# An expert stream with one unit outside its ring, half refills for three steps, and reordered first-pair work

### What is the reference?

```python
def reference(x, p, ...):
    h = x
    h = h + mixer_block(h, mix_norm, w_in, b_forget, w_branch, w_merge_gate, b_merge_gate, w_out)
    h = h + moe_block(rms_norm(h, ffn_norm), w_router, b_router, w_gate_up, b_gate_up, w_down, b_down)
    ple_gate = jax.nn.sigmoid(rms_norm(h, ple_norm) @ w_ple_gate)
    h = h + ple_gate * (p @ w_ple_proj)
    return rms_norm(h, final_norm)

# moe_block, for each expert e and the rows xb of the tokens that chose it:
    gu = xb @ w_gate_up[e] + b_gate_up[e]            # 1024 -> 2048
    glu = jnp.minimum(gu[:, ::2], 7.0)
    lin = jnp.clip(gu[:, 1::2], -7.0, 7.0)
    act = glu * jax.nn.sigmoid(1.702 * glu) * (lin + 1.0)
    y = act @ w_down[e] + b_down[e]                  # 1024 -> 1024
    # times the routing weight of the token, summed over its 4 experts
```

### What does the change do?

One unit, gu of pair 0, step 2, second expert (`OUTSIDE`), leaves the ring. It gets a place of its own, half of it in `fr_t` ("branches") and half in `gates_t[:, 2048:4096]`, and is loaded after unit 7. All later units move one place up in the ring. For three steps (gu 0 and dn 0 of pair 0, gu 0 of pair 1) TensorE signals after half of the step as well, and the first halves of the two units that take their places are loaded at that signal, the second halves at the end of the step. The gather of pair 1, into banks 0 and 1, moves ahead of the activation transposes and the down of pair 0, and `save_gathered(1)` with it. `begin_output` moves between the two dn steps of pair 0: it now only adds the down bias, as eight products of 32 rows by 256 columns, from a bias laid out in four groups of 32 partitions (in `small`, which grows from 780 to 924 columns) and routing weights repeated four times. `h` is added in pair 1, after its gu steps, by four products (`add_rows`).

```diff
+OUTSIDE = ("gu", 0, 2, 1)
+STREAM.remove(OUTSIDE)
 PLACE = {unit: u for u, unit in enumerate(STREAM)}
 N_UNITS = len(STREAM)
+HALF = [("gu", 0, 0), ("dn", 0, 0), ("gu", 1, 0)]
+SPLIT = [PLACE[kind, p, step, h] + RING for kind, p, step in HALF for h in range(2)]
...
-        bdown = fr_t[:, 1024:2048]
+        outside = [fr_t[:, :], gates_t[:, 2048:4096]]
...
+                if (kind, p, step, half) == OUTSIDE:
+                    eng.wait_ge(ld_outside, 32)
+                    continue
                 u = PLACE[kind, p, step, half]
                 fills = [v for v in range(u % RING, u + 1, RING) if STREAM[v][0] != "proj"]
-                eng.wait_ge(ld_unit[u % RING], 16 * len(fills))
+                loads = sum(2 if v in SPLIT else 1 for v in fills)
+                eng.wait_ge(ld_unit[u % RING], 16 * loads)
...
+            def load_half(u, s):
+
+                c = slice(2048 * s, 2048 * (s + 1))
+                sp.dma_start(ring[u % RING][:, c], rows_of_unit(*STREAM[u])[:, c]).then_inc(ld_unit[u % RING], 16)
...
-            sp.wait_ge(s_zero, 4)
-            sp.dma_start(bdown[0:E, :], a["b_down"][0]).then_inc(ld["b_down"], 16)
+            for n in range(4):
+                sp.dma_start(bdown[E * n:E * (n + 1), :], a["b_down"][0][:, 256 * n:256 * (n + 1)]).then_inc(ld["b_down"], 16)
             unit_ready(sp, "out4")
             for u in range(6, 8):
                 load_unit(u)
 
+            sp.wait_ge(ssq_made, TT + 4)
+            sp.dma_start(outside[0], rows_of_unit(*OUTSIDE)[:, 0:2048]).then_inc(ld_outside, 16)
+            unit_ready(sp, "rl1")
+            sp.dma_start(outside[1], rows_of_unit(*OUTSIDE)[:, 2048:4096]).then_inc(ld_outside, 16)
...
+                if u in SPLIT:
+                    if half_of(u - RING) == 0:
+                        sp.wait_ge(half_used, HALF.index(STREAM[u - RING][0:3]) + 1)
+                        for v in (u, u + 1):
+                            load_half(v, 0)
+                        for v in (u, u + 1):
+                            ring_used(sp, v - RING)
+                            load_half(v, 1)
...
-            unit_ready(pool, "pr7")
-            nc.gpsimd.memset(bdown, 0.0).then_inc(s_zero, 1)
...
+                if p == 0:
+                    save_gathered(1, (0, 1))
...
-                if p + 1 < PAIRS:
+                if 0 < p < PAIRS - 1:
...
-            link(v.memset(small[:, 0:2 * P], 0.0))
             link(v.tensor_tensor(wr, ew, ngt.unsqueeze(2).to_broadcast([P, TT, E]), ALU.mult))
-            v.tensor_copy(wp[:, :, 0:E], wr).then_inc(w_made, 1)
+            v.tensor_copy(wp.rearrange("p t (g e) -> p t g e", g=4),
+                          wr.unsqueeze(2).to_broadcast([P, TT, 4, E])).then_inc(w_made, 1)
...
+                def rows_at(m, j, half):
+                    if ("gu", p, m, half) == OUTSIDE:
+                        return outside[j]
+                    return slot_of("gu", p, m, half)[:, 2 * FF * j:2 * FF * (j + 1)]
+
                 def piece(n, m, j):
                     for half, c in enumerate(AB):
-                        w = slot_of("gu", p, m, half)
-                        last = mm(bank[4 + n][c, :], xg[:, ROWS * m + j, c], w[:, 2 * FF * j + CHUNK * n:2 * FF * j + CHUNK * (n + 1)],
+                        w = rows_at(m, j, half)
+                        last = mm(bank[4 + n][c, :], xg[:, ROWS * m + j, c], w[:, CHUNK * n:CHUNK * (n + 1)],
...
+                            if ("gu", p, m) in HALF and j == 0:
+                                last.then_inc(half_used, 1)
...
+                        if p == 0:
+                            begin_output()
...
+                        if ("dn", p, q) in HALF and (j, n) == (1, DN - 1):
+                            last.then_inc(half_used, 1)
...
-                pe.wait_ge(ld["b_down"], 16)
+                pe.wait_ge(ld["b_down"], 64)
+                for i in range(2):
+                    if i:
+                        pe.wait_ge(down_bias, i)
+                    for n in range(4):
+                        if n < 2:
+                            pe.wait_ge(xg_saved, 2 + n + 1)
+                        g = 2 * (n % 2) + i
+                        r = slice(E * g, E * (g + 1))
+                        last = mm(bank[n][:, 256 * i:256 * (i + 1)], combT[r, tok(n // 2)], bdown[r, :],
+                                  start=(i == 0), stop=False, skip_group_check=True)
+                    last.then_inc(down_bias, 1)
+
+            def add_rows():
+
                 for n in range(4):
-                    t, c = n // 2, slice(512 * (n % 2), 512 * (n % 2 + 1))
-                    mm(bank[n][:, :], ident, h[:, t, c], start=True, stop=False, skip_group_check=True)
-                    mm(bank[n][:, :], combT[:, tok(t)], bdown[:, c], start=False, stop=False, skip_group_check=True)
+                    mm(bank[n][:, :], ident, h[:, n // 2, 512 * (n % 2):512 * (n % 2 + 1)], start=False, stop=False, skip_group_check=True)
...
+                if p == 1:
+                    add_rows()
                 if p:
                     scatter_pair(p - 1)
                 else:
-                    begin_output()
+                    pe.wait_ge(wt_saved, 1)
+                    pe.wait_ge(hot_made, 2)
+                    gather(gather_done, (0, 1), by_rows)
```

More of the change, by code:

```diff
@@ L227, in build @@
         bgu = sb("b_gate_up", CHUNK)
-        small = sb("small", 780)
+        small = sb("small", 924)
         jobs_i = sb("jobs_i", 16, I32)
@@ L243, in slot_of @@
         def slot_of(kind, p, step=0, half=0):
+            assert (kind, p, step, half) != OUTSIDE
             return ring[PLACE[kind, p, step, half] % RING]
@@ L263, in cut @@
             return small[:, taken[0] - n:taken[0]]
[L265 to L286, removed]
         def region(t, start):
@@ L296, in region @@
             return take
+        lf = cut(2 * P).rearrange("p (t n) -> p t n", t=TT)
+        wp = lf
+        bdown = cut(D // 4)
+        before = region(bdown, 0)
+        gmix = before(KT)
+        bfb = before(FOX_HEADS)
+        bmgT = before(16)
+        brb = cut(E)
+        wrout = cut(KT * E).rearrange("p (k n) -> p k n", k=KT)
+        zff = before(16).rearrange("p (t n) -> p t n", t=TT)
+        aff = before(16).rearrange("p (t n) -> p t n", t=TT)
+        ssq = cut(2)
+        ssq_half = cut(8)
+        rstd = cut(2)
+        newton = cut(2)
+        mx = before(16)
+        sums = before(16)
+        m8 = cut(16).rearrange("p (t n) -> p t n", t=TT)
+        nmax = cut(2)
+        ngt = cut(2)
+        gple = cut(KT)
+        gffn = cut(KT)
+        jobf = cut(16)
+        m4 = jobf.rearrange("p (t n) -> p t n", t=TT)
         s3 = region(slot[3], 0)
@@ L400, in build @@
         jobs_made = sem("jobs_made")
+        down_bias = sem("down_bias_half_added")
+        ld_outside, half_used = sem("outside_unit_loaded"), sem("unit_half_used")
         ld_unit = [sem(f"unit_loaded{n}") for n in range(RING)]
@@ L512, in load_unit, with rows_of_unit, half_of @@
                 sp.dma_start(ring[u % RING], rows_of).then_inc(ld_unit[u % RING], 16)
+            def rows_of_unit(kind, p, step, half):
+                return (gu_runs if kind == "gu" else dn_runs)[2 * p + half][:, step]
+            def half_of(u):
+                return STREAM[u][3]
+            def load_half(u, s):
+                c = slice(2048 * s, 2048 * (s + 1))
+                sp.dma_start(ring[u % RING][:, c], rows_of_unit(*STREAM[u])[:, c]).then_inc(ld_unit[u % RING], 16)
             def load_fine(u, s):
```

### Where does the old version spend its time?

How to read it: one execution, slowest core, us unless ns; L and a number is a source line. 1 busy time by engine, 2 the same in 40 slices (tenths; PEclk the granted TensorE clock), 3 DMA queues, 4 the chain that set the end, 5 groups by cost and what they waited for, 6 DMA issues and landing times.

```text
span 1193.0 us, 12301 instructions
## 1 busy us (share of the span) xinstructions
PE 1128.0 (95%) x5322; PEld 548.9 (46%) x5322; DVE 276.3 (23%) x736; ACT 107.2 (9%) x229; POOL 2.4 (0%) x9
## 2 busy tenths in 40 slices
PE   8999999999999999989898989898989799999997
PEld 7868886734343433434242424243434234434344
DVE  3114212332512121303030303030212021313124
ACT  1014410200000000000000000000000010000012
POOL 0000000000000000000000000000000000000000
PEclk9999999999999999999999999999999999999999
DMA  9833349379999999999999999999999999999971
GB/s 346 322 141 141 141 165 402 139 319 426 427 428 428 426 428 426 428 428 427 427 428 428 427 427 429 427 427 428 428 426 428 426 425 428 425 428 427 416 325 37
DMA packets 44984, 443.16 MB, mean 371 GB/s; under 512 B 5320, under 2 KB 9952, under 8 KB 19456
## 3 DMA queue, kind: packets, MB, share of 16 engines
q1 hardware_dynamic: 44592, 442.05, 88.5%
q10 hardware_dynamic: 304, 0.28, 0.1%
q0 software_dynamic: 32, 0.01, 0.0%
HBM read 441.28 MB, written 1.05 MB: 371 GB/s over the span
## 4 chain that ended last, share of the span: by engine, by line
PE 60%; DMA 35%; SPq 3%; ACT 1%; issue 1%; DVE 0%; DVEq 0%
DMA slot<-in_w_gate_up 26%; PE bank L1498 18%; PE bank L1577 12%; PE bank L1230 12%; DMA down_slot<-in_w_gate_up 7%; PE bank L1476 5%; SPq L525 3%; PE bank L1668 2%; PE bank L1367 2%; DMA slot<-in_w_down 2%; PE bank L1437 1%; PE bank L1238 1%; ACT gates L613 1%; PE bank L1445 1%; DMA slot<-in_w_in 1%
## 5 line engine op out<-in xcount | busy, mean ns | idle before, releaser
L1498 PE MATMUL bank<-slot,gates 128*64 128x512 f32 x1664 | 388.1, 607 | 32.5 <-DMA slot<-in_w_gate_up 31.4
L1498 PEld LDWEIGHTS bank<-slot,gates 128*64 128x64 f32 x1664 | 129.6, 140 | 278.2 <-issue 275.9
L1577 PE MATMUL bank<-slot,gates 128*64 128x512 f32 x800 | 193.0, 599 | 3.9 <-ACT gates L613 3.6
L1015 DVE TENSOR_SCALAR xnT<-bank 128x256 f32<-128x256 f32 x64 | 27.1, 424 | 388.6 <-PE bank L1498 387.9
L1577 PEld LDWEIGHTS bank<-slot,gates 128*64 128x64 f32 x800 | 64.4, 138 | 104.6 <-issue 103.4
L1498 PE MATMUL bank<-down_slot,gates 128*64 128x512 f32 x384 | 100.4, 602 | 8.0 <-DMA down_slot<-in_w_gate_up 8.0
L719 ACT ACTIVATE xnT<-xnT 128x256 f32<-128x256 f32 x64 | 26.7, 417 | 781.3 <-DVE xnT L1015 781.3
L1230 PE MATMUL bank<-xnT,slot 128*128 128x256 f32 x384 | 83.5, 379 | 0.0
L1230 PEld LDWEIGHTS bank<-xnT,slot 128*128 128x128 f32 x384 | 72.8, 190 | 10.3 <-issue 0.5
L1577 PE MATMUL bank<-down_slot,gates 128*64 128x512 f32 x224 | 63.7, 595 | 1.2 <-ACT gates L613 1.2
L1437 PEld LDWEIGHTS bank<-xnT,h 128*128 128x128 f32 x480 | 57.8, 196 | 11.8 <-issue 11.8
(11 more groups left out here) (219 smaller groups left out, 646.6 us busy)
## 6 DMA issues: line engine op xcount, KB each, us to landing
slot<-in_w_gate_up SPq DMA_DIRECT2D x101, 2048.0 KB, 35.4
slot<-in_w_down SPq DMA_DIRECT2D x47, 2048.0 KB, 33.7
down_slot<-in_w_gate_up SPq DMA_DIRECT2D x23, 2048.0 KB, 35.2
down_slot<-in_w_down SPq DMA_DIRECT2D x13, 2048.0 KB, 34.0
slot<-in_w_merge_gate SPq DMA_DIRECT2D x2, 4096.0 KB, 14.1
slot<-in_w_gate_up SPq DMA_DIRECT2D x6, 1024.0 KB, 33.0
slot<-in_w_down SPq DMA_DIRECT2D x6, 1024.0 KB, 22.3
slot<-in_w_in SPq DMA_DIRECT2D x2, 2048.0 KB, 15.6
```

The costliest lines, as they stand in the source:

```text
L1015: v.tensor_scalar(glu[b], psum[:, 0:CHUNK:2], LIMIT, None, ALU.min).then_inc(clip_sem, 1)
L1498: last = mm(bank[4 + n][c, :], xg[:, ROWS * m + j, c], w[:, 2 * FF * j + CHUNK * n:2 * FF * j + CHUNK * (n + 1)], start=False, stop=(m == ...
L1577: last = mm(bank[6 + n][c, :], actT[:, 4 * q + j, c], slot_of("dn", p, q, half)[:, D * j + CHUNK * n:D * j + CHUNK * (n + 1)], start=(q == ...
```

### How fast was the old version?

| | before |
|---|---|
| time, median of 3 runs | 1195.15 us (1194.99 to 1195.21) |
| the profiled execution: its own time / its span | 1194.83 us / 1193.0 us |
| PE busy, share of span | 1128.0 us, 95% |
| DVE / ACT busy | 276.3 us / 107.2 us |
| HBM read | 441.28 MB, 371 GB/s over the span |
| DMA, q1's share of 16 engines' span | 88.5% |
| chain that ended last: PE / DMA / SPq | 60% / 35% / 3% |

### What was expected?

The expert weight stream, full at 427 GB/s up to the last w_down load, was taken to bound the kernel. 1195.15 - 7.6 + 1.7 gave 1189.3 us, stated as 1189.5 us, range 1187.3 to 1192.2 us.

### Faster or slower?

Change in run time: -0.38%.

The kernel takes 1191.26 us (median of 6 runs, 1189.68 to 1192.12) against 1195.08 us for the kernel before (6 runs): ratio 0.9962, interval 0.9952 to 0.9972. It is faster by 0.4%, and inside the forecast range of 1187.3 to 1192.2 us. The profiled execution took 1189.77 us with a span of 1187.8 us, against 1194.83 and 1193.0 us.

What follows compares the result with a forecast made beforehand.

Steps and rivals of the forecast that it cites:

- The hole closes, minus 7.6 us: At 239 to 247 us, outside unit and half-signal refill keep the stream flowing: minus 7.6 us.
- A new hole behind pair 0's second down step, plus 1.7 us: Step ends near 287.8 us, refill flows near 290 us, the earlier stream is there at 288.3 us: plus 1.7 us.
- the forecast that they cost nothing there: Adding h in pair 1 costs TensorE 4 us, which later idle time takes up.
- The sum: Whole kernel: 1195.15 - 7.6 + 1.7, or 1189.3 us, stated as 1189.5 us.
- The rival that was named as the strongest way to a slower kernel: Pair 0: TensorE waits on DVE for gathered rows or bias, releases fall 10 us back: 1198 us; slower by over 0.2%: 0.04.
- The delay of 2.2 us in the prediction: Ring refills: data flow about 2.2 us after the step or half step of TensorE that releases their place.

### Why was the prediction right, and where its sum was off?

**The main cause.** The expert weights stream at 427 GB/s up to the last load, on which the end of the kernel waits. Before the change that stream stood nearly still from 239 to 247 us (252, 29 and 347 GB/s in three stretches of 5 us), because the ring was full: no load was issued between 228.2 us and the end of TensorE's first expert step, at 244.9 us. After the change the three stretches are at 418, 429 and 421 GB/s, as one unit has a place outside the ring and the first refill is issued at half of that step. Counted from 229 to 349 us, lost streaming time fell from 7.8 to 2.3 us, that is by 5.5 us, and the last weights landed 5.2 us earlier (1143.4 for 1148.6 us). Over eight profiles of seven kernels the span less that lost time stays between 1185.2 and 1186.4 us; two of these spans are taken less 2.0 and 2.1 us by which their stream started late.

**"The hole closes, minus 7.6 us": right.** The outside unit fills it up to the half signal: its refill was issued at 241.64 us, where 241.2 us was forecast. The Trainium skill, in "Perfetto Trace Analysis", section "DMA Optimizations", says that splitting transfers may let some start sooner, and that the whole may end sooner if the DMA engines are generally idle. The trace agrees for the start of the first refill, where the issue moved from 244.9 to 241.6 us; the stream's engines stood idle in this hole, and are full behind it. With whole refills in place of the half ones the kernel took 1192.78 us, 0.7 us over the change run beside it (1192.07 us) and 1.8 to 2.2 us in the profiled spans.

**"A new hole behind pair 0's second down step, plus 1.7 us": right in place, and right in size in part by luck.** It is 1.5 us at 286 to 291 us. But the bias was put at 1.5 us and takes 2.33 us, so that the release came at 288.6 us and not at 287.8 us, which alone would have made the hole 2.5 us. The stream came there later as well: by an estimate from the release, the 2.2 us of delay and the hole, near 289.2 us where 288.3 us was forecast. The two errors of about 0.8 us cancelled. Leaving the bias out brought the release to 286.3 us and closed the hole, for 0.6 us of span. That release is what the change is now sensitive to: with the four products that add `h` (3.70 us) put back into pair 0, the span, less the 2.0 us by which the stream of that profile started late, was 3.7 us longer and the median 1194.82 us, 2.8 us over the change run beside it and nearly that of the kernel before. In pair 1 the same products leave no hole: the stream behind them runs at 423 to 426 GB/s. So the forecast that they cost nothing there is borne out.

**The parts don't add.** The outside unit alone, with whole refills and the work in its old order, gave 0.6 us by the medians and 1.4 us in the spans less the late start, though it brings 4.9 us of streaming into a 7.6 us hole: two later releases held the stream again. The half refills and the new order without the outside unit gave 0.8 and 1.5 us. Together they gave 3.8 and 5.2 us. Each part alone is worth little because another release, behind it or ahead of it, still sets the place of the stream.

**The sum.** Forecast was 1189.3 us, 5.9 us under the kernel before; the median came out 2.0 us higher. About 0.8 us of that are the terms: the profiled executions, which start alike, took 1194.83 and 1189.77 us, 5.1 us, and lost streaming fell by 5.5 us; the rest is within the 1.2 us spread of the span less lost time. The other 1.2 us are the base of the sum. It took the median before, 1195.15 us, as the one level of a run, but the runs of both kernels fall in groups some 2 us apart: 25 runs of the kernel before have 2 near 1193.4 us, 13 from 1194.6 to 1195.2 us and 10 from 1196.6 to 1197.3 us; 11 runs of the change have 4 at 1189.5 to 1190.1 us and 7 at 1191.2 to 1192.6 us. The median before lies in the group of its profile, the median of the change in the group above its own, so that 3.8 us was measured. By means of these runs it is 1195.6 to 1191.1 us, 4.5 us. The forecast range was wide enough for this, but not by much: the change's second median, 1192.07 us, lies 0.1 us inside its upper end.

The rival that was named as the strongest way to a slower kernel, TensorE waiting long for DVE in pair 0, came down to 0.88 us for the copy of `Y`, behind the second down step and so behind the release that counts.

### What carries over to other kernels?

Where a ring of buffers feeds a kernel bound by its stream, list for each refill when its release comes and when the stream would reach it; the stream's place is the latest of these, so one early hole is only worth closing down to the next tight release. Work ahead of that release costs about its full length (2.8 us by the medians and 3.7 us by the spans for 3.70 us here), and the same work a pair later, where releases run ahead of the stream, leaves no hole. Compare parts of such a change by the streaming time that each loses, since a difference of 2 us drowns in the spread of single runs.

### What did the runs show of the hardware that had not been expected?

Part of that spread arises in the first 20 us, in the same instructions. The first 32 matrix instructions of the mixer, in the change, and in the kernel with `h` in pair 0:

```profile
9.62 7.20 PE L1267 MATMUL bank<-slot 128*128 128x256 f32 x32 [1.02 <-DMA slot<-in_w_in]
```

```profile
9.47 9.21 PE L1267 MATMUL bank<-slot 128*128 128x256 f32 x32 [0.79 <-DMA slot<-in_w_in]
```

They took 7.20 us in six profiles and 9.21 and 9.34 us in two, and everything behind them, the load of unit 6 too, is 1.9 to 2.1 us later. That this lasts to the end of the kernel is read from the sum: without taking it off, the span less lost time would be 1187.7 and 1188.5 us in these two, outside the 1185.2 to 1186.4 us of the others. The difference lies in the first of these instructions: of those that begin before 14 us, the median one takes 634 ns with `h` in pair 0 and 378 ns in the change. The granted clock reads 1.00 in that stretch in all of them, so the records don't tell why. It may account for a step of about 2 us between groups of runs; what makes the third group of the kernel before stays open.

A load takes a while to reach full rate after an empty queue. In the kernel with `h` in pair 0, behind the issue at 294.07 us:

```profile
294.75:295.00 0.25, 0.09 (x8) 0.12 (x13) 0.22 (x3) 0.00 (x0) 0.00 (x0) 1.00 0.00 0
295.00:295.25 0.25, 0.25 (x8) 0.15 (x16) 0.21 (x2) 0.00 (x0) 0.00 (x0) 1.00 3.03 590
295.25:295.50 0.25, 0.25 (x16) 0.00 (x0) 0.22 (x2) 0.00 (x0) 0.00 (x0) 1.00 0.80 131
295.50:295.75 0.25, 0.25 (x16) 0.00 (x0) 0.22 (x2) 0.00 (x0) 0.00 (x0) 1.00 0.91 197
295.75:296.00 0.25, 0.25 (x10) 0.04 (x2) 0.21 (x2) 0.00 (x0) 0.00 (x0) 1.00 0.57 131
296.00:296.50 0.50, 0.50 (x9) 0.21 (x6) 0.43 (x3) 0.00 (x0) 0.00 (x0) 1.00 0.46 131
296.50:297.00 0.50, 0.50 (x6) 0.21 (x4) 0.43 (x3) 0.00 (x0) 0.00 (x0) 1.00 0.85 360
297.00:298.00 1.00, 1.00 (x8) 0.30 (x6) 0.86 (x5) 0.00 (x0) 0.00 (x0) 1.00 0.95 410
```

First data are recorded 0.9 us after the issue begins, 0.6 us after it ends. The first quarter of a microsecond with data reads 590 GB/s, but the first microsecond with data averages 262 GB/s and the second 246, and full rate comes 2.9 us after the issue. At 427 GB/s these rows lose 1.8 us from the issue to 298 us. The delay of 2.2 us in the prediction, which counts from the end of TensorE's step, stands, a little high, for this ramp and the 0.2 us from the step's end to the issue. The Trainium skill, in "DMA: Bandwidth & Descriptors", section "Latency and other measured facts", gives about 600 ns to the first byte on the hardware path (HWDGE), which the sync engine's loads take. Counted from the end of the issue the trace agrees with it, at 0.6 us; counted from its start it is 0.9 us.
